# A hybrid decoder layer on eight cores: the two halves of the tokens exchange their tile sizes

**Profiler page.** One profiled execution on the slowest core, in us unless ns is written; L12 is line 12 of the kernel. 1 busy time (PEld: TensorE's weight loads), 2 busy tenths in 40 slices (PEclk: granted clock), 3 DMA queues, 4 the chain that ended last, 5 costly groups with the idle time before them and its releaser, 6 DMA issues.

```text
span 1500.8 us, 25165 instructions; the slowest of 8 cores (1487.0 to 1500.8 us)
## 1 busy us (share of the span) xinstructions
PE 1370.8 (91%) x7717; PEld 729.5 (49%) x7789; DVE 875.0 (58%) x1651; ACT 525.7 (35%) x1228; POOL 334.8 (22%) x474
## 2 busy tenths in 40 slices
PE   4899999998967988987887999999999998999996
PEld 2466666545523434443433445566666643444443
DVE  2454545555816756766575566676767754545646
ACT  4301011357823224233354655433233332232113
POOL 1000000000122434543431031343333310000000
PEclk9899999998988999999999999999999999999998
DMA  9735434256694875646345584555646352545433
GB/s 207 182 59 78 67 64 73 37 122 126 149 206 106 221 178 113 146 105 136 86 99 136 144 194 91 106 121 111 129 102 127 72 94 44 104 88 125 93 73 112
DMA packets 107935, 173.58 MB, mean 116 GB/s; under 512 B 26376, under 2 KB 64288, under 8 KB 107808
## 3 DMA queue, kind: packets, MB, share of 16 engines
q0 software_dynamic: 26784, 86.16, 35.2%
q1 hardware_dynamic: 81024, 85.84, 18.5%
HBM read 219.95 MB, written 38.16 MB: 172 GB/s over the span
## 4 chain that ended last, share of the span: by engine, by line
PE 76%; DVE 7%; DMA 7%; issue 5%; ACT 3%; POOL 1%; SPq 1%; DVEq 0%; ACTq 0%; POOLq 0%
PE pd L830 73%; DMA zg_t<-b_buf 2%; PE pr L830 2%; DVE b_buf L1334 2%; DVE b_xn L1334 1%; DMA b_ring<-wst 1%; ACT b_buf L1082 1%; DMA b_mixed<-st_gla 1%; ACT L1082 1%; DMA o_ssd_s<-b_ST 1%; DVE b_x L1334 1%; DVE b_buf L1404 0%; ACT b_rstd L1082 0%; DVE b_gT L1334 0%; DMA o_gla_s<-b_buf 0%
## 5 line engine op out<-in xcount | busy, mean ns | idle before, releaser
L830 PE MATMUL pd<-b_xn,b_ring 128*128 128x384 bf16 (+2 forms) x4001 | 784.6, 353 | 41.6 <-DVE b_xn L1334 16.7
L830 PEld LDWEIGHTS pd<-b_xn,b_ring 128*128 128x128 bf16 x4040 | 396.4, 99 | 401.9 <-issue 78.5
L830 PE MATMUL pd<-b_gT,b_ring 128*128 128x384 bf16 (+2 forms) x1782 | 335.1, 345 | 6.4 <-DVE b_x L1334 4.7
L1082 ACT ACTIVATE b_buf<-pd 128x384 f32<-128x384 f32 (+1 forms) x274 | 147.0, 540 | 509.9 <-PE pd L830 478.8
L1334 DVE SCALAR_TENSOR_TENSOR b_buf<-b_buf,pd 128x384 f32<-128x384 f32 (+1 forms) x220 | 133.5, 607 | 304.4 <-ACT b_buf L1082 303.5
L1597 POOL DMA_DIRECT2D b_ring<-wst x186 | 104.0, 560 | 778.6 <-PE pd L830 758.7
L830 PEld LDWEIGHTS pd<-b_gT,b_ring 128*128 128x128 bf16 x1800 | 174.6, 99 | 150.7 <-issue 8.6
L1334 DVE SCALAR_TENSOR_TENSOR b_x<-pd,b_x 128x384 f32<-128x384 f32 (+2 forms) x328 | 192.2, 597 | 85.4 <-PE pd L830 83.3
L1331 DVE TENSOR_TENSOR b_gT<-b_buf,pd 128x384 bf16<-128x384 f32 (+1 forms) x220 | 133.7, 608 | 52.7 <-PE pd L830 39.9
L830 PE MATMUL pd<-b_ring,b_xn 128*128 128x512 bf16 x396 | 93.6, 385 | 6.6 <-ACT b_buf L1082 5.6
L1334 DVE SCALAR_TENSOR_TENSOR b_xn<-b_x,b_pv,b_rstd 128x384 bf16<-128x384 f32 (+1 forms) x120 | 78.6, 705 | 25.3 <-ACT b_rstd L1082 25.2
(11 more groups left out here) (143 smaller groups left out, 1028.4 us busy)
## 6 DMA issues: line engine op xcount, KB each, us to landing
b_ring<-wst POOLq DMA_DIRECT2D x120, 512.0 KB, 7.1
b_ring<-wst POOLq DMA_DIRECT2D x32, 384.0 KB, 5.3
b_ring<-wst POOLq DMA_DIRECT2D x32, 320.0 KB, 4.6
zg_t<-b_buf SPq DMA_DIRECT2D x34, 256.0 KB, 6.3
b_bca<-acum_t SPq DMA_DIRECT2D x17, 512.0 KB, 6.5
b_qkb<-qkb_t SPq DMA_DIRECT2D x17, 384.0 KB, 5.0
yT<-b_buf SPq DMA_DIRECT2D x24, 192.0 KB, 3.2
b_xc<-xc_t SPq DMA_DIRECT2D x17, 256.0 KB, 4.8
```

The source lines that it names most:

```text
L830: return e.matmul(out, lhsT=lhsT, rhs=rhs, start=start, stop=stop)
L1082: return e.activation(out=out, in_=in_, func=func, **kw)
```

**Old kernel.**

- time, median of 3 (lowest to highest): 1501.06 us (1498.25 to 1502.57)
- the profiled execution: 1503.56 us, span of its slowest core 1500.8 us
- busy in the span: TensorE, VectorE, ScalarE, GpSimd: 1370.8 us (91%), 875.0 (58%), 525.7 (35%), 334.8 (22%)
- granted clock of TensorE, mean of the core shown: 0.967
- TensorE busy in 0:25, 25:50, 50:100 us: 7.68, 21.18, 47.04 us
- TensorE busy in 420:470 us: 30.10 us, granted clock 0.83
- TensorE busy in 470:520, 520:600, 600:700, 700:800, 800:850 us: 45.78, 68.79, 89.74, 82.58, 43.11 us
- TensorE busy in 900:1000, 1000:1100, 1100:1200 us: 98.66, 99.41, 99.67 us
- TensorE busy in 1440:1480, 1480:1501 us: 37.89, 8.75 us

**Task.**

```python
def _layer(x, ssd0, conv0, gla0, ...):
    x = x + 0.5 * _swiglu(_rms(x, g_ffn1), w_ffn1_in, w_ffn1_out)
    mix, new_state = _mixer(_rms(x, g_mix), ssd0, conv0, gla0, w_in, ...)
    x = x + mix
    x = x + 0.5 * _swiglu(_rms(x, g_ffn2), w_ffn2_in, w_ffn2_out)
    return x, new_state          # y = _rms(x, g_final)

# _mixer: z, xbc, dt, q, k, v, g, gk_lr = h @ w_in; a causal convolution of width 4 over xbc, silu
# SSD, chunk by chunk
    scores = jnp.einsum('bihn,bjhn->bijh', cc, bc) * decay          # C B^T
    y = (jnp.einsum('bijh,bjhp->bihp', scores, xdt)
         + jnp.einsum('bihn,bhpn->bihp', cc, s) * jnp.exp(acum)[..., None])
    s_new = (s * jnp.exp(acum[:, -1, :])[:, :, None, None]
             + jnp.einsum('bjhn,bjhp->bhpn', bc * to_end[..., None], xdt))
# GLA, chunk by chunk
    o = (jnp.einsum('bijh,bjhv->bihv', att, vc)
         + jnp.einsum('bihd,bhdv->bihv', qc * jnp.exp(bcum), s))
    s_new = s * jnp.exp(bcum[:, -1])[..., None] + jnp.einsum('bjhd,bjhv->bhdv', kd, vc)
```

**Modification.** Half 0 becomes the sample chunk and chunks 1 to 7 (1024 columns, two tiles of 512), half 1 becomes chunks 8 to 16 (1152 columns, three tiles of 384). The order of the stages stays. The last FFN output of half 1 goes tile by tile in 384, 384, 192, 192 columns, where it was 512, 256, 256. Beside that:

- Recurrence: the slots of half 0 are 9 apart from chunk to chunk (8 before) and begin three slots later; those of half 1 are 8 apart (9 before). The matmul B C^T has a unit of its own, `gt`, behind the transposes `xs`.
- Projections: the sums of decays `DE` and `AT` come in the loop over `XB`; their input `dtA` has its own buffer; `AT` takes its output buffer from another ring. The loads for the first chunk come after all stores of z and g.
- FFN output tiles: the next norm is woven in from 2 units in, where it was 4. Three output tiles are in half 1.
- The start: the first tile of x has 512 columns; the loads of parameters, constants and convolution state come behind a wait for ring slot 5.
- The end: part of the final products (`Y2`) go as a GpSimd product and a ScalarE copy with a scale, and the last tile may use eight output buffers, where it was four.

```diff
@@ -165,13 +165,13 @@
 NOB = 8
-OB_GATES, OB_XBC, OB_END = (0, 1, 2, 3, 6, 7), (0, 1, 2, 3, 4, 5), (0, 1, 2, 3)
+OB_GATES, OB_XBC, OB_END, OB_LAST = (0, 1, 2, 3, 6, 7), (0, 1, 2, 3, 4, 5), (0, 1, 2, 3), tuple(range(8))
...
-TILES = [[(0, 384), (384, 384), (768, 384)], [(1152, 512), (1664, 512), (1664, 256), (1920, 256)]]
-NTILE = [3, 2]
-BASE = [0, 1152]
-CHUNKS = [list(range(0, 9)), list(range(9, 17))]
+TILES = [[(0, 512), (512, 512)], [(1024, 384), (1408, 384), (1792, 384), (1792, 192), (1984, 192)]]
+NTILE = [2, 3]
+BASE = [0, 1024]
+CHUNKS = [list(range(0, 8)), list(range(8, 17))]
@@ -208,11 +208,11 @@
     for before, ti in zip(tiles, tiles[1:]):
-        out += ahead(of_tile(ti), last(before), 4)
+        out += ahead(of_tile(ti), last(before), 2)
...
-HEAD = [3, 4]
+HEAD = [4, 3]
@@ -257,7 +257,7 @@
         if ti == nt - 1:
-            part += [("DT", h), q[0], ("GA", h, ti), ("DU", h)] + nxt[:1] + [q[1], ("DE", h)] + [("AT", h, c) for c in range(0, len(CHUNKS[h]), 4)] + nxt[1:2]
+            part += [("DT", h), q[0], ("GA", h, ti), ("DU", h)] + nxt[:1] + [q[1]] + nxt[1:2]
@@ -281,10 +281,12 @@
             out.append(("XF", h) + xb[k - 3])
+        if k == 1:
+            out.append(("DE", h))
+        if k in (2, 3, 4) and 4 * (k - 2) < len(CHUNKS[h]):
+            out.append(("AT", h, 4 * (k - 2)))
...
             out += nxt[10:11]
-        if k == n and nxt:
-            out += [("LDa", 0), ("LDqkb", 0), ("LDv", 0)]
@@ -293,11 +295,12 @@
         return out
-    return out + [("LDxc", 0)] + nxt[2:10] + late[:2] + nxt[11:] + [("LS", q) for q in range(3)] + late[2:] + [("LDz", 0), ("LDg", 0)]
+    loads = [("LD" + w, 0) for w in ("a", "qkb", "xc", "v", "z", "g")] + [("LS", q) for q in range(3)]
+    return out + nxt[2:10] + late[:2] + nxt[11:] + late[2:] + loads
...
 def sample_slots():
-    s = [[("R", 0), ("gq1", 0)], [("seg", 0), ("gq2", 0)], [("xs", 0), ("scm", 0), ("LDqkb", 1), ("LDa", 1)], [("xd", 0)],
+    s = [[("R", 0), ("gq1", 0)], [("seg", 0), ("gq2", 0)], [("xs", 0), ("gt", 0), ("scm", 0), ("LDqkb", 1), ("LDa", 1)], [("xd", 0)],
@@ -314,14 +317,14 @@
         return [("LD" + w, nxt)] if nxt is not None else []
-    return [[("R", p), ("gq1", p)], [("seg", p), ("gq2", p)], [("xs", p), ("scm", p)] + ld("qkb") + ld("a"), [("xd", p)],
+    return [[("R", p), ("gq1", p)], [("seg", p), ("gq2", p)], [("xs", p), ("gt", p), ("scm", p)] + ld("qkb") + ld("a"), [("xd", p)],
...
-    slots = [[]] + (sample_slots() if h == 0 else [])
+    slots = [[], [], [], []] + sample_slots() if h == 0 else [[]]
@@ -373,26 +376,26 @@
     o += ffn_units(0, 0, lambda ti: norm(0, 0, ti + 1) if ti + 1 < nA else [], lambda ti: norm(1, 0, ti))
-    o.insert(o.index(("N1", 0, 0, nA - 1)) + 1, ("AX",))
+    o.insert(o.index(("N1", 1, 0, 0)) + 1, ("AX",))
     o += proj_units(0, lambda ti: norm(1, 0, nA - 1) if ti == 0 else [], norm(0, 1, 0) + norm(0, 1, 1)[:2])
-    u = ffn_units(0, 1, lambda ti: norm(0, 1, 1)[2:] if ti == 0 else [], lambda ti: norm(1, 1, ti))
-    pu = proj_units(1, lambda ti: norm(1, 1, 1) if ti == 0 else [], [])
+    u = ffn_units(0, 1, lambda ti: norm(0, 1, 1)[2:] if ti == 0 else norm(0, 1, 2) if ti == 1 else [], lambda ti: norm(1, 1, ti))
+    pu = proj_units(1, lambda ti: norm(1, 1, nB - 1) if ti == 0 else [], [])
     k = pu.index(("XH", 1, 0, 0))
-    o += merge(u + pu[:k], rec_slots(0, 8)) + pu[k:]
+    o += merge(u + pu[:k], rec_slots(0, 9)) + pu[k:]
...
     u = ffn_units(1, 0, lambda ti: norm(2, 0, nA - 1) if ti == 0 else [], none)
-    o += merge(u, rec_slots(1, 9))
+    o += merge(u, rec_slots(1, 8))
...
     fin = lambda h, ti: [("YS", h, ti), ("Y1", h, ti)] + [("Y2", h, ti, kc) for kc in range(8)]
-    u = ffn_units(1, 1, lambda ti: norm(2, 1, 1) if ti == 0 else [], lambda ti: fin(1, ti), (0, 2, 3))
+    u = ffn_units(1, 1, lambda ti: norm(2, 1, nB - 1) if ti == 0 else [], lambda ti: fin(1, ti), (0, 1, 3, 4))
...
     o += u[:k] + weave(u[k:n], fins) + u[n:]
-    o += fin(1, 3)
+    o += fin(1, 4)
@@ -498,9 +501,16 @@
                 i["rs"] = self.at[("Y1", h, ti)]["ac"] + 2
-                c["dv"] += 1
-                take(i, "ob", OB_END, None)
-                rread = ("dv", c["dv"])
+                i["x"] = self.xready[(h, ti, kc)]
+                take(i, "ob", OB_END if ti < NTILE[h] else OB_LAST, None)
+                i["pool"] = (h, ti) == (1, 1) or (ti == 4 and kc in (1, 4, 7))
+                if i["pool"]:
+                    c["pl"] += 1
+                    c["ac"] += 1
+                else:
+                    c["dv"] += 1
+
+                rread = ("pl", c["pl"]) if i["pool"] else ("dv", c["dv"])
@@ -626,12 +636,10 @@
                 i["du"] = self.dt_ready[CHUNKS[u[1]][0]]
-                take(i, "ob", OB_GATES, None)
+                take(i, "ob", OB_XBC, None)
...
                 c["ac"] += 1
-                self.room[u[1]] = max(self.room[u[1]], i["du"])
-                self.roompe[u[1]] = c["pe"]
@@ -734,7 +742,8 @@
         dts = v3(gd[:, 0:72], 9)
-        dtA = v3(gd[:, 72:144], 9)
+        dtAf = sb("dtA", 72)
+        dtA = v3(dtAf, 9)
@@ -915,9 +924,9 @@
                             mm(o[:, 0:8], m[0], dtA[:, 0, :])
-                            x = mm(o[:, 8:], m[1], gd[:, 80:72 + 8 * n])
+                            x = mm(o[:, 8:], m[1], dtAf[:, 8:8 * n])
                         else:
-                            x = mm(o, m[1], gd[:, 72:72 + 8 * n])
+                            x = mm(o, m[1], dtAf[:, 0:8 * n])
@@ -952,7 +961,7 @@
-                def seg(p):
+                def gt(p):
@@ -960,6 +969,7 @@
                 def xst(p):
+                    at.wait_ge("ldxc", 16 * (p + 1))
@@ -1090,7 +1100,7 @@
                     t0, n, gsl, xsl = xtile(h, ti)
-                    if (j, h) == (0, 1):
+                    if (j, h) == (0, 1) and ti < 2:
@@ -1102,6 +1112,13 @@
+
+                def Y2(i, h, ti, kc):
+                    n = xtile(h, ti)[1]
+                    if i["pool"]:
+                        o = buf[i["ob"][0][0]][:, 0:n]
+                        at.wait_ge("pl", i["pl"] + 1)
+                        act(o, o, AF.Copy, scale=pv[:, PV_GF + kc:PV_GF + kc + 1]).then_inc(sem["ac"], 1)
@@ -1186,7 +1203,6 @@
                     b = Dk[i["pe"] % 4]
-                    at.wait_ge("pe", P.roompe[h])
@@ -1357,6 +1373,8 @@
                     t0, n, gsl, xsl = xtile(h, ti)
+                    if i["pool"]:
+                        return
@@ -1595,6 +1613,16 @@
+
+                def Y2(i, h, ti, kc):
+                    t0, n, gsl, xsl = xtile(h, ti)
+                    if i["pool"]:
+                        b, until = i["ob"][0]
+                        if until:
+                            at.wait_ge(*until)
+                        at.wait_ge("ac", i["rs"])
+                        at.wait_ge("dv", i["x"])
+                        tt(buf[b][:, 0:n], xT[:, kc, gsl], rstd[:, 0:n], ALU.mult).then_inc(sem["pl"], 1)
@@ -1707,7 +1735,10 @@
                     t0, n, gsl, xsl = xtile(h, ti)
-                    at.wait_ge("dv", i["dv"] + 1)
+                    if i["pool"]:
+                        at.wait_ge("ac", i["ac"] + 1)
+                    else:
+                        at.wait_ge("dv", i["dv"] + 1)
@@ -1834,16 +1865,16 @@
                 for kc in range(8):
-                    e.dma_start(out=xT[:, kc, 0:384], in_=xv[:, kc, 0:384]).then_inc(sem["xk%d" % kc], 16)
+                    e.dma_start(out=xT[:, kc, 0:512], in_=xv[:, kc, 0:512]).then_inc(sem["xk%d" % kc], 16)
...
                     if (h, ti) == (1, 0):
+                        at.wait_ge("w5", 16)
...
                         e.dma_start(out=ch, in_=sconv_d.rearrange("p (k s) -> p k s", k=8)).then_inc(sem["conv"], 16)
-                        at.wait_ge("w5", 16)
```

More of the change, by code:

```diff
@@ L429, in __init__ @@
         turn = dict(ob=0, th=0, sc=0, pa=0)
-        self.row_rel, self.room, self.roompe = {}, {}, {}
+        self.row_rel, self.room = {}, {}
         self.states = {}
@@ L811, in slotv @@
             return ring[:, (s % NR) * 2048:(s % NR + 1) * 2048]
-        xsem = {(0, 0): "x0", (0, 1): "x1", (0, 2): "x2", (1, 0): "x3", (1, 1): "x4"}
+        xsem = {(0, 0): "x0", (0, 1): "x1", (1, 0): "x2", (1, 1): "x3", (1, 2): "x4"}
         rowS = [r[:, 0:176].rearrange("p (s t) -> p s t", s=16) for r in row]
@@ L850, in N1 @@
                     at.wait_ge("onesb", 1)
-                    sums(i, (lambda kc: sqm[:, kc, 0:n]) if (j, h) == (0, 1) else (lambda kc: X[:, kc, xsl]), n)
+                    sums(i, (lambda kc: sqm[:, kc, 0:n]) if (j, h) == (0, 1) and ti < 2 else (lambda kc: X[:, kc, xsl]), n)
                 def Y1(i, h, ti):
@@ L1069, in _ @@
                 dense = dict(N1=N1, Y1=Y1, FA=FA, FB=FB, GD=GD, XB=XB, QK=QK, GK=GK, DT=DT, DE=DE, AT=AT, TM=TM, WO=WO)
-                rec = dict(seg=seg, xs=xst, y=y, att=att, om=om, mix=mix, om0=om0, SQb=SQb, y0=y0)
+                rec = dict(gt=gt, xs=xst, y=y, att=att, om=om, mix=mix, om0=om0, SQb=SQb, y0=y0)
```

(4 more changed lines are left out.)

**Estimate beforehand.** TensorE was taken to bound the kernel, busy 91% of the 1501 us span. Terms of -28 +12 -6 -2 gave about -24 us, some three quarters trusted: 1483 us, range 1466 to 1503.

**Effect.** The kernel now needs 1.7% less time.

The changed kernel takes 1475.07 us (median of 4, 1473.78 to 1478.8); the ratio to the kernel before is 0.9834 with a 95% interval of 0.9805 to 0.9863. On 1501 us that is 25 us less. Single runs were disturbed and much slower (1541 to 1729 us, against 1464 to 1505 otherwise), and these runs are left out of every median and ratio here. Differences between two kernels are therefore given from their ratios, and not from their medians.

A forecast was written before the change was run, and what follows sets the result against it.

The forecast's parts named there:

- The raw sum: Whole kernel: -28 +12 -6 -2, about 24 us less.
- the discount of a quarter: Whole kernel: of the sum of about -24 us, only some three quarters were trusted, giving 1483 us.
- The cause: Whole kernel: dense work stays as it is, so the change is worth what it does to TensorE's waits.
- B C^T was mis-sized: First recurrence: moving B C^T one slot later, behind the transposes, takes away 12 of a 15.0 us wait.
- The first recurrence stage: Recurrence of half 0: 28 of 50 us idle go, 12 by B C^T, 16 by the slower pace.
- The second recurrence stage: FFN2 of half 0, nine chunks under 1024 columns: 4 us idle per 100 of its 300, 12 us added.
- The feared case: FFN2 of half 0 stalls at the rate of 700:800, taking 50 us: about 1513 us; slower given 0.14.
- The projections: End of the projections: DE and AT move away from TensorE waits of 10.1 and 5.4 us, 6 us less.
- The start: Start of the kernel: a longer first tile and later parameter loads make it 2 us better.
- The end: Last stage: 192-column matmuls hardly cheaper than 256 (150 ns), some 3 us lost; GpSimd products give about that back.
- The dense work costs the same in either size: Dense matmuls: a column costs 0.43 ns at 384 columns and 0.45 at 512, so swapping halves leaves dense work unchanged.

**Why the prediction was right, and which steps were not.**

The forecast was 1483 us with a range of 1466 to 1503; 1475.07 us lies in it. The raw sum, 24 us less, met the 25 measured, and the discount of a quarter put on it made the forecast too cautious. Stage by stage most terms were near. That their sum met the time is luck all the same, for the gain came in good part from other parts of the change than the prediction said, and the cost of the clock was not in it.

- **The cause.** The prediction said that the change is worth what it does to waits in the first recurrence, by the slower pace that exchanging the halves gives and by moving B C^T. The main cause of the gain is what goes beside the exchange, and in the changed kernel the largest single part of that is B C^T behind the transposes. With that alone put back, the changed kernel took 1501.67 us (ratio to before 1.0013) in place of 1475.07 (0.9834): the whole gain is gone. With the loads of the first chunk put back ahead of the last stores it was 10 us slower (1488.96 us, 0.9900), and with the sums of decays put back ahead of the convolution 6 us slower (1484.27 us, 0.9872). The exchange of the halves brings nothing beside these parts: with it, its pace, its start and its end undone, and the rest kept, the kernel took 1464.54 us (0.9771), 9 us less than the change. About 5 of these are the split of the final products, and the other 4 lie within the intervals (0.9798 without the split, 0.9771 without end and exchange).
- **How the parts add up.** 27, 10 and 6 us are more than the 25 gained, since what B C^T is worth depends on the halves. On the old halves all the kept parts together bring 35 us, of which B C^T alone brings 9.6 and the others 25. Of its 27 us on the new halves, some 17 (an estimate, 27 less 9.6) only keep the exchange from costing that much more. The norm woven in from 2 units, the later loads of parameters and the output buffer of the sums were not run by themselves, and the exchange was not separated from its pace.
- **B C^T was mis-sized: 12 us expected.** On the kernel before, the move alone is worth 9.6 us, and in the changed kernel 27. At 8 slots from chunk to chunk B C^T follows the last chunk's transposes with no dense work between, and waits for ScalarE's copy: 17.7 us in eight waits when put back. The exchange puts nine chunks at that pace in the second stage, under FFN2 of half 0. And the stops went with a slower clock: over the same matmuls (1615 and 1616) 14.5 us more idle time and 14.2 us more busy time, with a granted clock of 0.94 against 0.98. The prediction counted only idle time.
- **The first recurrence stage.** Expected: 28 us less idle time, 12 by B C^T and 16 by pace. Measured: 35.8 (56.6 to 20.8). B C^T alone took 16.7 of it on the old halves, and 21.4 come with the exchange.
- **The second recurrence stage, nine chunks under 1024 columns.** Expected: 12 us more. Measured: 15.3 (5.9 to 21.2). Sign and size held, and this with the losses elsewhere is what makes the exchange worthless. The feared case, in which this stage takes 50 us and the kernel 1513 (its own terms give 1515), did come near with B C^T put back: 35.7 us idle and a slower clock.
- **The projections.** Expected: 6 us less, from moving the sums of decays away from two waits of 10.1 and 5.4 us. Idle time of the two stages fell by 7.1 (22.2 to 15.1), but the first of the two waits was misread. It is no wait for the sums: 9.1 us of it stand where a copy on ScalarE waits for its output buffer until a store of z or g has landed, and this came back as 9.7 us with the loads put back. The sums, put back, brought waits of 6.5 and 3.8 us. The order of the loads, which gained 10 us, had no term in the prediction. The exchange costs 6.0 us of idle time in half 0's projections at the same time (5.6 to 11.6).
- **The start.** 2 us better expected from a longer first tile and later loads; it is 0.5 worse in idle time (26.2 to 26.7), and with the exchange undone and the first tile at 384 columns it is 24.1. The first 32 matmuls on the weights take 9.47 us where they took 7.89, and behind them TensorE waits 7.1 us for the next tile.
- **The end.** The prediction let 3 us of dearer matmuls be offset by the products on GpSimd. Both were wrong. A matmul of 192 columns took 109 ns (8.7/80), not the 150 of one of 256. And the split is a cost: TensorE stood 7.2 us for squares queued behind ScalarE's scaled copies; with the products on VectorE the kernel took 1468.77 us. Idle time of the last stage rose by 2.6 us (19.1 to 21.7).
- **The dense work costs the same in either size.** This held: 0.45 ns a column for 384 and 0.43 for 512, and 1368.5 us busy against 1370.8.

**What to carry to other kernels.**

When two interleaved chains share a bank, look at what falls in the same slot: one chain's last read and the next one's first write needed a unit of other work between them here, and moving two matmuls by a slot can be worth more than rebalancing the stages. Moving load from a stage with stalls to one without gains only what the second stage does not lose; price both, and try the change without the move, since a bundle that wins can hide a part that loses. A copy on ScalarE that waits for a slower engine holds up all that is queued behind it, so an "idle" engine is free only if nothing on the path follows in its order.

**What was not expected of the hardware.**

- Short stops can cost twice: eight waits of at most 3.0 us (17.7 us in all) went with 14 us of slower matmuls in the same stage, at a mean granted clock of 0.94 against 0.98. What a single stop of that length does to the clock was not separated, and 6.7 us of idle time in 100 went with a clock of 1.00 elsewhere in the changed kernel.
- 192 columns took 109 ns a matmul where 256 had taken 150, a part of each at the lower clock (0.67 in the last 21 us before, 0.76 in the last 28 changed). So the price read from the 256-column row was not one of the shape: in runs without a stop 256 columns took 120 ns (first row, before) and 192 took 87 (second row, changed), 0.47 and 0.45 ns a column.

```profile
1474.50 1.80 PE L830 MATMUL pd<-b_gT,b_ring 128*128 128x256 bf16 x15
...
1445.72 3.05 PE L839 MATMUL pd<-b_gT,b_ring 128*128 128x192 bf16 x35 [0.36 <-DVE b_x L1350]
```
